# mLSTM gates and rotary tables computed inside a run of projections

## What was changed

`mlstm_gates` and `rope_tables` are no longer a block. They become a guest of `dense`: four small programs (`sync`, `pe`, `act`, `dve`) that `dense` calls on each engine after that engine's work for an item, and that act at the first five items from `ml_qk` on. Both gates' weights lie in one tile of 64 columns (32 for each gate), so that 24 matmuls replace 48, and the second gate is read from partitions 32 to 39. Scratch tiles lie in the arena that the feed-forward's parts have left, and SyncE waits for the feed-forward's last tile before it loads into it.

```diff
-def dense(nc, e, tag, steps, buf):
+def dense(nc, e, tag, steps, buf, guest=None):
...
+        beside = guest(sb, pb, sem, links) if guest else None
...
+                if beside:
+                    beside.sync(sp, it.n)
...
                         products(it)
+                        if beside:
+                            beside.pe(pe, it.n)
...
                             upper(following(it))
+                        if beside:
+                            beside.act(act, it.n)
...
                             lower(following(it))
+                        if beside:
+                            beside.dve(dve, it.n)
...
+        def sync(sp, at):
+            if at != first + 1:
+                return
+            sp.wait_ge(links.tile_done, behind.items[-1].done[-1])
...
+        def pe(eng, at):
+            if at == first + 1:
+                eng.wait_ge(lo_ready, 1)
                 for k in range(DT):
+                    nc.tensor.matmul(pg[:, :], wh[:, k, :], xh[:, k, :], start=k == 0, stop=False)
+                    nc.tensor.matmul(pg[:, :], wh[:, k, :], xl[:, k, :], start=False, stop=False)
+                    last = nc.tensor.matmul(pg[:, :], wl[:, k, :], xh[:, k, :], start=False, stop=k == DT - 1)
                 last.then_inc(mm_done, 1)
+            if at == first + 4:
+                eng.wait_ge(dve_done, 2)
...
+        def act(eng, at):
+            if at == first:
+                eng.wait_ge(loaded, 32)
+                nc.scalar.activation(wh[:, :, :], raw[:, :, :], ACT.Copy).then_inc(hi_ready, 1)
+            if at == first + 1:
+                eng.wait_ge(r_ready, 1)
+                nc.scalar.activation(sinr[:, :], ang[:, :], ACT.Sin)
...
+            if at == first + 2:
...
+                eng.wait_ge(mm_done, 1)
+                nc.scalar.activation(ig[:, :], pg[0:H, :], ACT.Identity, bias=e.cols[0:H, b:b + 1]).then_inc(act_done, 1)
+                nc.scalar.activation(f[:, :], pg[32:32 + H, :], ACT.Copy).then_inc(act_done, 1)
...
+            if at == first + 4:
+                eng.wait_ge(dve_done, 1)
+                nc.scalar.activation(rows[:, 1, :], m[:, :], ACT.Exp, scale=-1.0)
+                eng.wait_ge(turned, 1)
+                nc.scalar.activation(ccol[:, :, :], pc[:, :, :], ACT.Copy)
...
             with ExitStack() as s3:
                 dense(nc, e, "mix", [cut_z, hy_gate, hy_out, cut_y, rw_gate, rw_out, cut_m, mix_out] + steps +
-                      [final, norm, ml_qk, ml_v, ml_og], buf(s3, "mix"))
-            mlstm_gates(nc, e, I, h, rows, ccol, rope_tables(nc, e, I, cosr, sinr))
+                      [final, norm, ml_qk, ml_v, ml_og], buf(s3, "mix"), along)
```

More of the change, by code:

```diff
@@ L543, in dense @@
             sraw, acc, sps = sb("sraw", [P, DT // 2, widest]), sb("acc", [P, widest]), pb("sps", [P, L])
+        links = Kept()
+        links.spare, links.tile_done = rs, tile_done
+        beside = guest(sb, pb, sem, links) if guest else None
         block = s.enter_context(nc.Block())
@@ L2246, in _, with mlstm_gates, programs @@
             nc.vector.tensor_scalar(e.shift_keep[:, :], e.shift_keep[:, :], -1.0, 1.0, ALU.mult, ALU.add)
-def mlstm_gates(nc, e, I, h, rows, ccol, also):
+def mlstm_gates(nc, e, I, h, rows, ccol, cosr, sinr, beside, behind):
     H = A_HEADS
[L2256 to L2264, removed]
-        xh, xl = h
[L2266 to L2271, removed]
+    def programs(sb, pb, sem, links):
+        raw = placed(e, 32, 1, F32)[:, 0, :].rearrange("p (k n) -> p k n", n=2 * 32)
+        wh, wl = (placed(e, at, 1, F32R)[:, 0, :].rearrange("p (k n) -> p k n", n=2 * 32) for at in (33, 34))
+        pos = placed(e, 35, 1, mybir.dt.int32)[:, 0, :]
+        ang, n, r = (floats(e, at, 1)[:, 0, :] for at in (36, 37, 38))
+        ones, zeros, ig, f, af, m, F, M = (floats(e, at, 1)[0:H, 0, :] for at in (39, 0, 1, 2, 3, 4, 5, 6))
+        inv = sb("inv", [P, 1])
+        pg, pc = pb("pg", [2 * 32, L]), links.spare[:, 0:TT * H].rearrange("p (t h) -> p t h", h=H)
+        loaded, angles_in, mm_done, act_done = sem("g_loaded"), sem("g_angles_in"), sem("g_mm_done"), sem("g_act_done")
+        dve_done, turned, hi_ready, lo_ready = sem("g_dve_done"), sem("g_turned"), sem("g_hi_ready"), sem("g_lo_ready")
+        r_ready, abs_ready, c_ready, steps = sem("g_r"), sem("g_abs"), sem("g_c"), sem("g_steps")
+        st = Steps(steps)
+        xh, xl = h
+        first = beside.items[0].n
+        G = Kept()
+        def sync(sp, at):
+            if at != first + 1:
+                return
+            sp.wait_ge(links.tile_done, behind.items[-1].done[-1])
+            begin = 2 * H * A_QK + A_HEADS * P
@@ L2273, in _ @@
             for g in range(2):
-                sp.dma_start(raw[:, g, :, :], I["a_w_in_2"][0, :, at + g * H:at + g * H + P]
+                sp.dma_start(raw[:, :, 32 * g:32 * g + 32], I["a_w_in_2"][0, :, begin + g * H:begin + g * H + 32]
                              .rearrange("(k p) n -> p k n", p=P)).then_inc(loaded, 16)
[L2276 to L2281, removed]
+            sp.dma_start(pos, I["positions_2"][0, :].partition_broadcast(P)).then_inc(angles_in, 16)
@@ L2282, in _ @@
+            sp.dma_start(inv[:, :], I["c_invfreq"]).then_inc(angles_in, 16)
+        def pe(eng, at):
+            if at == first + 1:
+                eng.wait_ge(lo_ready, 1)
                 for k in range(DT):
-                    nc.tensor.matmul(ps[:, :], wh[:, g, k, :], xh[:, k, :], start=k == 0, stop=False)
-                    nc.tensor.matmul(ps[:, :], wh[:, g, k, :], xl[:, k, :], start=False, stop=False)
-                    last = nc.tensor.matmul(ps[:, :], wl[:, g, k, :], xh[:, k, :], start=False, stop=k == DT - 1)
+                    nc.tensor.matmul(pg[:, :], wh[:, k, :], xh[:, k, :], start=k == 0, stop=False)
+                    nc.tensor.matmul(pg[:, :], wh[:, k, :], xl[:, k, :], start=False, stop=False)
+                    last = nc.tensor.matmul(pg[:, :], wl[:, k, :], xh[:, k, :], start=False, stop=k == DT - 1)
@@ L2286, in _ @@
                 last.then_inc(mm_done, 1)
[L2287 to L2333, removed]
+            if at == first + 4:
+                eng.wait_ge(dve_done, 2)
+                for t in range(TT):
+                    last = nc.tensor.transpose(pc[:, t, :], ig[:, t * P:(t + 1) * P], e.ident[0:H, 0:H])
+                last.then_inc(turned, 1)
@@ new lines, in act @@
+        def act(eng, at):
[5 more added lines that the diff above has]
+                nc.scalar.activation(sinr[:, :], ang[:, :], ACT.Sin)
+                nc.scalar.activation(r[:, :], ang[:, :], ACT.Abs).then_inc(abs_ready, 1)
+                eng.wait_ge(c_ready, 1)
+                nc.scalar.activation(cosr[:, :], r[:, :], ACT.Sin)
+            if at == first + 2:
+                b = COL["a_gate_b_2"]
+                eng.wait_ge(mm_done, 1)
+                nc.scalar.activation(ig[:, :], pg[0:H, :], ACT.Identity, bias=e.cols[0:H, b:b + 1]).then_inc(act_done, 1)
+                nc.scalar.activation(f[:, :], pg[32:32 + H, :], ACT.Copy).then_inc(act_done, 1)
+                eng.wait_ge(act_done, 2)
+                nc.scalar.activation(f[:, :], f[:, :], ACT.Identity, bias=e.cols[0:H, b + 1:b + 2]).then_inc(act_done, 1)
+                eng.wait_ge(act_done, 3)
+                nc.scalar.activation(af[:, :], f[:, :], ACT.Abs).then_inc(act_done, 1)
+                eng.wait_ge(act_done, 4)
+                nc.scalar.activation(af[:, :], af[:, :], ACT.Exp, scale=-1.0).then_inc(act_done, 1)
+                eng.wait_ge(act_done, 5)
+                nc.scalar.activation(af[:, :], af[:, :], ACT.Ln, bias=1.0).then_inc(act_done, 1)
+            if at == first + 4:
[3 more added lines that the diff above has]
+                nc.scalar.activation(ccol[:, :, :], pc[:, :, :], ACT.Copy)
@@ new lines, in then, with dve @@
+        def then(dve, ins):
+            dve.wait_ge(steps, st.mark(ins))
+        def dve(eng, at):
+            if at == first:
+                eng.wait_ge(hi_ready, 1)
+                nc.vector.tensor_tensor(wl[:, :, :], raw[:, :, :], wh[:, :, :].bitcast(F32), ALU.subtract)\
+                    .then_inc(lo_ready, 1)
+                then(eng, nc.vector.memset(ones[:, :], 1.0))
+                then(eng, nc.vector.memset(zeros[:, :], 0.0))
+            if at == first + 1:
+                eng.wait_ge(angles_in, 32)
+                then(eng, nc.vector.tensor_copy(ang[:, :], pos))
+                then(eng, nc.vector.tensor_scalar(ang[:, :], ang[:, :], inv[:, 0:1], None, ALU.mult))
+                then(eng, nc.vector.tensor_scalar(n[:, :], ang[:, :], 1 / TWO_PI, ROUND, ALU.mult, ALU.add))
+                then(eng, nc.vector.tensor_scalar(n[:, :], n[:, :], ROUND, None, ALU.subtract))
+                for part in (PI_A, PI_B, PI_C):
+                    then(eng, nc.vector.scalar_tensor_tensor(ang[:, :], n[:, :], -part, ang[:, :], ALU.mult, ALU.add))
```

(28 more changed lines are left out.)

## The computation

```python
def mlstm_mixer(h, w_in, gate_b, head_g, w_out):
    proj = h @ w_in                                   # 1024 -> 3088 columns
    q, k, v, ig, fg, og = jnp.split(proj, splits, axis=-1)   # ig, fg: 8 columns each
    i_pre = (ig + gate_b[0]).transpose(0, 2, 1)
    f_pre = (fg + gate_b[1]).transpose(0, 2, 1)
    hh = mlstm_chunkwise(..., i_pre, f_pre)           # log_sigmoid(f), cumulative sum, running max
    return (rmsnorm(hh, head_g) * sigmoid(og)) @ w_out

def rope_tables(positions):
    ang = positions[..., None] * inv                  # reduced to [-pi, pi] in the kernel
    return jnp.cos(ang), jnp.sin(ang)
```

## Where the time went without the edit

| what | value |
|---|---|
| median of 3 runs | 3196.14 us (3194.76 to 3200.9) |
| profiled execution | 3203.16 us, span 3201.4 us |
| PE busy | 2800.8 us (87%) |
| DVE busy | 1592.0 us (50%) |
| ACT busy | 872.6 us (27%) |
| mean granted TensorE clock | 0.923 of full speed |

### One profiled run, no edit

One profiled execution on the slowest core, in us unless ns is written; L12 is line 12 of the kernel. 1 busy time (PEld: TensorE's weight loads), 2 busy tenths in 40 slices (PEclk: granted clock), 3 DMA queues, 4 the chain that ended last, 5 costly groups with the idle time before them and its releaser, 6 DMA issues. The chain is left out here.

```text
span 3201.4 us, 40245 instructions
## 1 busy us (share of the span) xinstructions
PE 2800.8 (87%) x17297; PEld 2187.0 (68%) x17297; DVE 1592.0 (50%) x2116; ACT 872.6 (27%) x1114; POOL 402.0 (13%) x376
## 2 busy tenths in 40 slices
PE   7999997788587669999998979589999659889997
PEld 5888874777462458788886863368888436668886
DVE  5555455666744453465545225654264536353342
ACT  3222244111234112322213233332222333332221
POOL 1111001111001210021100001212030100021110
PEclk9999998999797789999998987789999779989999
DMA  5554520000120012355553310123244200222331
GB/s 161 162 161 158 174 89 21 3 3 3 35 73 20 0 60 92 99 158 165 158 165 124 104 31 2 53 66 112 92 138 132 59 30 2 92 66 92 96 102 53
DMA packets 267299, 272.78 MB, mean 85 GB/s; under 512 B 10559, under 2 KB 248102, under 8 KB 266927
## 3 DMA queue, kind: packets, MB, share of 16 engines
q1 hardware_dynamic: 251760, 208.32, 21.3%
q0 software_dynamic: 15360, 61.87, 5.8%
HBM read 268.07 MB, written 2.10 MB: 84 GB/s over the span
## 5 line engine op out<-in xcount | busy, mean ns | idle before, releaser
L851 DVE TENSOR_TENSOR mlp_wl<-mlp_raw,mlp_wh 128x2048 fp32r<-128x2048 f32 x74 | 190.0, 2567 | 280.4 <-ACT mlp_wh L745 280.4
L851 DVE TENSOR_TENSOR mix_wl<-mix_raw,mix_wh 128x2048 fp32r<-128x2048 f32 (+2 forms) x66 | 153.2, 2321 | 236.2 <-ACT mix_wh L745 236.1
L665 PE MATMUL mix_ps<-h_mix_hi,mix_wh 128*128 128x512 f32 x624 | 245.2, 393 | 9.0 <-ACT mix_wh L745 9.0
L667 PE MATMUL mix_ps<-h_mix_lo,mix_wh 128*128 128x512 f32 x624 | 243.7, 391 | 0.0
L745 ACT ACTIVATE mix_wh<-mix_raw 128x2048 fp32r<-128x2048 f32 (+2 forms) x66 | 117.6, 1781 | 236.0 <-PE mix_ps L671 162.1
L745 ACT ACTIVATE mlp_wh<-mlp_raw 128x2048 fp32r<-128x2048 f32 x74 | 140.5, 1899 | 144.0 <-PE mlp_ps L671 88.8
L665 PE MATMUL ffn_ps<-h_rw_hi,ffn_wh 128*128 128x512 f32 x448 | 175.3, 391 | 0.0
L667 PE MATMUL ffn_ps<-h_rw_lo,ffn_wh 128*128 128x512 f32 x448 | 174.3, 389 | 0.0
L671 PE MATMUL mix_ps<-h_mix_hi,mix_wl 128*128 128x512 f32 x624 | 154.2, 389 | 0.0
L665 PE MATMUL mlp_ps<-view,mlp_wh 128*128 128x512 f32 x384 | 150.1, 391 | 0.0
L667 PE MATMUL mlp_ps<-view,mlp_wh 128*128 128x512 f32 x384 | 149.5, 389 | 0.0
(11 more groups left out here) (566 smaller groups left out, 6065.4 us busy)
## 6 DMA issues: line engine op xcount, KB each, us to landing
mlp_raw<-in_mlp_w SPq DMA_DIRECT2D x64, 1024.0 KB, 5.3
ffn_sraw<-in_ada_w POOLq DMA_DIRECT2D x34, 768.0 KB, 5.2
ffn_raw<-in_ffn_w_gu SPq DMA_DIRECT2D x44, 512.0 KB, 5.1
mix_raw<-in_ffn_w_gu SPq DMA_DIRECT2D x44, 512.0 KB, 4.6
mix_sraw<-in_ada_w POOLq DMA_DIRECT2D x22, 768.0 KB, 5.2
mix_raw<-in_a_w_in SPq DMA_DIRECT2D x12, 1024.0 KB, 5.3
mix_sraw<-in_kv_ada_w POOLq DMA_DIRECT2D x12, 768.0 KB, 5.0
ffn_raw<-in_w_in SPq DMA_DIRECT2D x8, 1024.0 KB, 5.2
```

Of the source, the lines that this page charges most:

```text
L665: nc.tensor.matmul(ps[:, it.banks[t], :], w(h, k, t), xh[:, k, :], start=it.first and k == it.k0, stop=False)
L667: nc.tensor.matmul(ps[:, it.banks[t], :], w(h, k, t), xl[:, k, :], start=False, stop=False)
L851: nc.vector.tensor_tensor(slot(wl, it), slot(raw, it), slot(wh, it).bitcast(F32), ALU.subtract)\
```

## Measured

About level: a run takes 0.32% less time than it did.

| kernel | runs | median | range |
|---|---|---|---|
| before | 13 | 3200.64 us | 3194.16 to 3203.85 |
| after | 13 | 3189.19 us | 3179.82 to 3197.76 |

The ratio of after to before is 0.9968, with a 95% interval of 0.9958 to 0.9977. The change makes the kernel faster by 11 us of the 34 us that were forecast. The profiled execution of after took 3192.73 us (span 3190.9 us).

A forecast was written before the change was run, and what follows sets the result against it. TensorE was taken to bound the last projections, and a serial chain the gates' block behind them. Saving 31 us net there plus 3 us from the clock gave 34 us, or 3162 us, range 3155 to 3169 us.

The forecast's parts named there:

- 36.85 us of the gates' block go: Between the projections' last take-out (1887.11 us) and ccol (1923.96 us): the gates' block lies wholly on the path, so 36.85 us go.
- 5.9 us come back: Inside the projections: 24 gate matmuls cost 5.3 us and four transposes 0.59 us; ScalarE and VectorE work should fit idle time.
- the strongest way to end slower: In the projections: in-order hooks stall them, 46.4 us replace 36.85, about 3206 us; slower by over 0.2% had chance 0.03.
- Net of this, 31 us are saved: Gates' block and projections: the 36.85 us removed, less TensorE's share of the guest inside the projections, save 31 us.
- 3 us from the clock: At the heads' start: reaching them at full clock wins at most 6 us; half is counted, 3 us.

## Looking back

### Why the prediction was wrong

The forecast was 3162 us, 34 us less than before; measured were 11 us less. The main cause is a cost that the forecast has no term for: the change shifts the weight tiles of a whole run of projections by 128 bytes in SBUF, and at full clock TensorE then starts a matmul every 0.2327 us in place of 0.2268. The run has 2,928 matmuls of this kind, so that 6 ns on each would be some 17 us. Measured were 16.6 us: the run took 738.64 us in the changed kernel and 722.05 us with its tiles put back and the guest kept, with 31 us of it at half clock in both. A second profile of the changed kernel had 735.68 us for the run, with 24 us at half clock. With the tiles back the kernel took 3164.85 us, inside the forecast range of 3155 to 3169 us. An unused 128-byte pad put into the kernel before, without the rest of the change, made its run 17.5 us longer and the kernel 0.6% slower (0.37% to 0.83%).

Step by step:

- *36.85 us of the gates' block go.* This held. From the projections' last matmul to the heads' first it was 39.96 us and is 3.14 us.
- *5.9 us come back, for 24 matmuls and four transposes, and the rest of the guest hides in idle time of ScalarE and VectorE.* This held too, and the strongest way to end slower (hooks that stall the projections) did not happen. With the tiles back, the run with the guest took 722.05 us against 715.93 before, 6.1 us more. Two readings were slightly low, without harm: 0.22 us for a matmul came from a count that takes in matmuls cut off by the window's ends (the pace was 0.227), and VectorE's busiest stretch of the old block had 5.58 us of work (8.2 us from 1898.60 us), not 4.80.
- *"Net of this, 31 us are saved", which is 36.85 us less the 5.9 us.* This is the step that failed. It charges the projections for what the guest adds, at the pace that they had before, and takes everything else in that run as unchanged. But the change also moves an allocation: ccol, 128 bytes, came to lie ahead of the run's buffers. The whole run lost pace by it at full clock, from 1163 us on, some 600 us ahead of the guest's first matmul. A clue was in the trace before: the gates' own matmuls, whose weight tile lay 45184 bytes behind the streamed activations (128 past a multiple of 256), followed each other after 0.233 us at full clock, while the projections, at a multiple of 256, had 0.227. The first 13 of these 48 matmuls ran at half clock, 0.427 us apart, as the projections are at half clock.
- *3 us from the clock, if TensorE reaches the heads at full clock.* Full clock at their border is not enough, and the size is lost in the scatter. The clock fell during the pause ahead of the heads in one execution of the changed kernel, and 2 us into the heads in another. The first had 57 us at half clock in the heads and took 116.12 us for them, the second took 105.28 us, the kernel before 105.87 us. With the tiles back it was 102.11 us, a gain of 3.8 us in that execution. Three matmuls that bridged the pause let the heads open at full clock, but the clock fell 5 us later all the same, and nothing was gained. What decides when it falls stays open.

The sum with what was measured is 36.8 - 6.1 - 16.6 = 14.1 us, against 11.4 us between the medians. The missing 2.7 us would fit executions in which the heads get less of the full clock, but no run isolates them. Nor is the whole effect of putting the tiles back accounted for. Between the medians it is 24.3 us, 7.7 us more than the run's 16.6 us. In the two profiles the heads differ by 14 us through the clock, so that the 3164.85 us inside the forecast range owe something to the clock as well. Whether the slow pace of the run has a share in where the clock falls afterwards is not settled: in three profiles with the slow pace the heads took 116.12, 111.74 and 105.28 us, in five with the fast pace 102.11 to 105.91 us.

Where the 6 ns come from inside the chip was not shown. What was shown is what they depend on. Shifting activations, arena and weight tiles together by 128 bytes cost nothing (716.82 us for the run), though the weights then had the addresses that were slow before. Shifting the weights against the activations by 256 or 512 bytes cost nothing either, by 32, 64 or 128 it did. Shifting the low parts of the weights alone, with some small tiles behind them, slowed the matmuls with low parts (395 ns) and not those with high parts (390 ns) where each kind runs in a stretch of its own. The Trainium skill, in "SBUF — State Buffer", section "Who interferes with whom", gives TensorE two SBUF read ports, one for the streamed operand and one for the weight load, that are independent. In pace the runs differ from this: matmuls followed each other 2.6% more slowly when the two tiles did not lie a multiple of 256 bytes apart, though the address alone made no difference. That the two reads get in each other's way would explain it, and is not shown.

### What to carry to other kernels

A change that moves an allocation moves every tile behind it: compare the tiles' addresses as well as the instructions, and compare the pace of matmuls in stages that the change leaves alone, since the busy share shows full use in both cases. On a run like this one that is bound by TensorE, keep the weight tiles a multiple of 256 bytes from the activations that are streamed against them, by putting small odd tiles behind the large ones or at the far end of SBUF. A gain from TensorE's clock at the border of two stages needs more than one profile before it is put into a sum.

### What the runs showed of the hardware

- Matmuls of 128x512 with a weight load of 128 columns between each two went at 0.2268 us when the weight tile lay a multiple of 256 bytes from the streamed tile, and at 0.2327 us at 128 bytes past one, with the granted clock at 1.00 and TensorE busy throughout in both. It also holds where no other engine has work to speak of: in the last stretch of the changed kernel's projections each eight matmuls in a row took 2.03 us, and 1.98 us before.
- At half clock the distance did not show: matmuls of the mixing run were 0.427 us apart in both kernels.
- The guest's own 24 matmuls, with weight loads of 64 columns from a tile at a multiple of 256 bytes, were 0.230 us apart, so that the 0.2268 us hold for loads of 128 columns alone.
- The clock granted to the heads differed between two executions of one program: a mean of 0.55 in the first 36 us in one and 0.77 in the other, 116.12 and 105.28 us for the stage.
